# First tile's expert gather beside its own routing, in an encoder layer with retrieved experts

## What was changed

Of each sequence, the first tile is gathered beside its own routing. VectorE copies the first tile's part of a head's list straight into the tile's buffers in SBUF and signals `listed`; GpSimd waits for a head's list at a time. Each head of the routing has four slots for a group, and the first tile's groups run six slots behind (`OVER`); the last six of them stand behind the routing (`rest`). In sequence 1 the first six slots hold the last six groups of sequence 0's last tile. The sums of such a first tile are on PE, in banks O and XV. `attend(1)` so carries three tiles of sequence 0 (90 groups ahead of the routing where it carried 112), and three tiles of sequence 1 are left for the end. PE computes a head's queries and key scores one head ahead, and the query chunks are loaded one head further ahead. The norm of the next sequence's input moves behind the routing.

The hooks of attention and gates get new numbers and otherwise stay as they were; ScalarE's side follows VectorE's.

```diff
+def head_pairs(eng, tallies, per_turn, last=True):
+    yield 0
+    with turns(eng, HEADS // 2 - (1 if last else 2), tallies, per_turn) as i:
+        yield i + 1
+    if not last:
+        yield HEADS // 2 - 1
...
+    def of_head(turn, j, k):
+        return (3 * turn - 5, k + 1) if j else (3 * turn - 3, k)
...
+class RouteHooks:
+    def __init__(self, before, own, s):
+        self.before, self.own, self.tile = Hooks(before if s else None), Hooks(own), NT * s
+    def of_slot(self, i, b, k):
+        if isinstance(i, int) and i == 0:
+            if 4 * b + k < OVER:
+                return self.before, 0, GPT - OVER + 4 * b + k, self.tile - 1
+            return self.own, 0, 4 * b + k - OVER, self.tile
+        return self.own, 4 * i + 2 * b - OVER // 2, k, self.tile
+    def front(self, i, b, k):
+        hook, base, n, tile = self.of_slot(i, b, k)
+        if isinstance(base, int) and (base, n) == (0, 0):
+            hook.begin(tile)
+        hook.front(base, n, tile)
+    def back(self, i, b, k):
+        hook, base, n, tile = self.of_slot(i, b, k)
+        hook.back(base, n, tile)
+        if isinstance(base, int) and (base, n) == (0, GPT - 1):
+            hook.end(tile)
+    def back_from_begin(self, i, b, k):
+        hook, base, n, tile = self.of_slot(i, b, k)
+        if isinstance(base, int) and (base, n) == (0, 0):
+            hook.begin(tile)
+        self.back(i, b, k)
+    def rest(self):
+        for n in range(GPT - OVER, GPT):
+            self.own.front(0, n, self.tile)
+            self.own.back(0, n, self.tile)
+        self.own.end(self.tile)
...
-DIL_HOOKS = 11 * PAIRS - GPT
+OVER = 6
+DIFF_HOOKS = 3 * HEADS
+MERGE_HOOKS = DIFF_HOOKS + 11 * PAIRS - 2 * GPT
+GATE_HOOKS = MERGE_HOOKS + PAIRS
+OUT_HOOKS = GATE_HOOKS + 3 * C // 2
+POST_HOOKS = OUT_HOOKS + C // 2
+assert POST_HOOKS + 2 == GPT - OVER
...
-def gather_alone(eng, gather, tallies, per_turn):
-    begin, front, back, end = gather
-    seq = SEQS - 1
-    with turns(eng, NT // 2, tallies, per_turn) as i:
-        for b in range(2):
...
+def gather_alone(eng, gather_of):
+    for tile in range(NT * (SEQS - 1) + 1, NT * SEQS):
+        begin, front, back, end = gather_of(tile)
+        b = tile % 2
+        begin(tile, b)
...
-        SUMS = ((O, PV), (S[0], S[1]))
-        EVERY_SUM = {bank: 1 for pair in SUMS for bank in pair}
+        def sum_banks(tile):
+            return (O, XV) if tile % NT == 0 else ((O, PV), (S[0], S[1]))[tile % 2]
+        TILE_IN = [sum(16 if n % NT == 0 else 48 for n in range(tile % 2, tile + 1, 2)) for tile in range(SEQS * NT)]
+        def summed_on_pe(tile, n):
+            return n - (NT - 1) * GPT * (tile // NT)
...
                 query_chunks(0, 0)
-                with turns(sp, HEADS // 2 - 1, t, {"chunk": 4}) as i:
+                query_chunks(1, 1)
+                query_chunks(2, 0)
+                with turns(sp, HEADS // 2 - 2, t, {"chunk": 4}) as i:
                     for b in range(2):
-                        query_chunks(2 * i + b + 1, 1 - b)
                         store_record(2 * i + b, b)
+                        query_chunks(2 * i + b + 3, 1 - b)
+                store_record(HEADS - 4, 0)
                 query_chunks(HEADS - 1, 1)
+                store_record(HEADS - 3, 1)
                 store_record(HEADS - 2, 0)
...
+                tile = NT * s
+                pool.dma_start(h2_tile[:, tile % 2, :], h2_d[tile]).then_inc(tile_in[tile % 2], 16)
+                pool.wait_ge(listed, HEADS * s + 1)
+                gather_u(tile, 0, 0)
+                for r in range(3):
+                    gather_u(tile, 0, r + 1)
+                    gather_v(tile, 0, r)
+                pool.wait_ge(listed, HEADS * s + 2)
+                gather_u(tile, 0, 4)
+                own_loads(tile, s)
+                gather_v(tile, 0, 3)
+                with pool.Fori(1, HEADS - 1) as head:
+                    for r in range(3):
+                        gather_u(tile, head, r + 1)
+                        gather_v(tile, head, r)
+                    pool.wait_ge(listed, head + (HEADS * s + 2))
+                    gather_u(tile, head, 4)
+                    gather_v(tile, head, 3)
+                for r in range(3):
+                    gather_u(tile, HEADS - 1, r + 1)
+                    gather_v(tile, HEADS - 1, r)
+                    if r == 1:
+                        for j in range(2):
+                            pool.wait_ge(record_out[j], 16 * HEADS * (s + 1))
+                        tile_loads(tile + 1)
+                gather_v(tile, HEADS - 1, 3)
...
+                hook = RouteHooks(None, gather(NT * s), s)
+                def query(b, j):
+                    bank = (PA, XA)[j]
+                    chunk_landed(2 * b + j)
+                    pe.wait_ge(bank.emptied, used[bank].n)
+                    product(bank, lambda c: w[:, 2 * b + j, c * P:(c + 1) * P], lambda c: hT[:, c, :], C,
+                            first=(j == 0))
+                def key_scores(b, j):
+                    pe.wait_ge((PA, XA)[j].emptied, used[(PA, XA)[j]].n)
+                    pe.wait_ge(S[j].emptied, used[S[j]].n)
+                    for tile in range(NT):
+                        mm = pe.matmul(S[j][:, tile * P:(tile + 1) * P], qhalf[j][:, tile * P:(tile + 1) * P],
+                                       w[:, 2 * b + j, C * P:(C + 1) * P], start=True, stop=True)
+                        if (j, tile) == (1, 0):
...
+                query(0, 0)
+                query(0, 1)
+                key_scores(0, 0)
+                key_scores(0, 1)
+                for i in head_pairs(pe, t, {**IN4, PA: 2, XA: 2, S[0]: 2, S[1]: 2}, last=False):
+                    for b in range(2):
+                        final = isinstance(i, int) and 2 * i + b == HEADS - 1
+                        for j in range(2):
+                            if not final:
+                                query(1 - b, j)
+                            hook.back_from_begin(i, b, j)
+                            if not final:
+                                key_scores(1 - b, j)
+                        for k in range(2, 4):
+                            hook.back_from_begin(i, b, k)
...
+                hook.rest()
...
+                beside_route = RouteHooks(beside, alone(NT * s), s)
+                for i in head_pairs(dve, t, {S[0]: 2, S[1]: 2, "rec": 2, "step": 48}):
                     for b in range(2):
                         for j in range(2):
-                            hook.front(i * 2, 16 + 2 * b + j, 3)
-                            hook.back(i * 2, 16 + 2 * b + j, 3)
-                        for j in range(2):
+                            beside_route.front(i, b, j)
+                            beside_route.back(i, b, j)
...
+                        beside_route.front(i, b, 2)
+                        beside_route.back(i, b, 2)
...
+                        beside_route.front(i, b, 3)
+                        beside_route.back(i, b, 3)
...
+                        dve.tensor_copy(experts[:, 0, ds((2 * i + b) * K16, K16)], expert_f[:, 0:K16])\
+                            .then_inc(listed, 1)
...
+                        dve.tensor_scalar(shares[:, 0, ds((2 * i + b) * K16, K16)], gexp[:, 0:K16], grec[:, 0:1],
+                                          None, ALU.mult)
...
+                if s + 1 < SEQS:
+                    dve.wait_ge(x_in, 16 * (s + 2))
+                    normalise(oaT, oaT)
...
                 for j in range(2):
                     dve.wait_ge(stage_out[j], 16 * NT * (s + 1))
-                hook.end(3)
+                beside_route.rest()
```

More of the change, by code:

```diff
@@ L121, in key_tiles, with rounds @@
     return range(max(tile - 1, 0), min(tile + 2, NT))
[L124 to L129, removed]
+def rounds(written_out, eng, count, tallies, per_turn):
+    if written_out:
+        yield from range(count)
+    else:
+        with turns(eng, count, tallies, per_turn) as i:
+            yield i
+def head_pairs(eng, tallies, per_turn, last=True):
[4 more added lines that the diff above has]
+        yield HEADS // 2 - 1
 def heads_of_attention(eng, tallies, per_turn, head):
@@ L157, in front @@
             last = isinstance(group, int) and group == GPT - 1
-            pair = (NT * self.seq + tile) * GPT // 2 + base + k // 2
-            self.gather[1]((NT * self.seq + tile) * GPT + group, pair, group, k % 2, tile % 2, last)
+            pair = tile * GPT // 2 + base + k // 2
+            self.gather[1](tile * GPT + group, pair, group, k % 2, tile % 2, last)
     def back(self, base, k, tile):
@@ L163, in back, with end @@
             group = 2 * base + k
-            pair = (NT * self.seq + tile) * GPT // 2 + base + k // 2
-            self.gather[2]((NT * self.seq + tile) * GPT + group, pair, group, k % 2, tile % 2)
+            pair = tile * GPT // 2 + base + k // 2
+            self.gather[2](tile * GPT + group, pair, group, k % 2, tile % 2)
+    def end(self, tile):
+        if self.gather:
```

(98 more changed lines are left out.)

145 lines of the change are left out of this document (64 added, 81 removed).

## The computation

```python
def peer(h, w_query, sub_keys_1, sub_keys_2, expert_u, expert_v):     # TOK_CHUNK = 128 tokens, 8 heads, top 16
    xt = h.reshape((B * S) // TOK_CHUNK, TOK_CHUNK, D)                  # D = 1024, 128 x 128 experts
    def chunk(xc):
        q = (xc @ w_query).reshape(TOK_CHUNK, PEER_HEADS, 2, PEER_HALF)
        s1 = jnp.einsum('thd,hkd->thk', q[:, :, 0], sub_keys_1)
        s2 = jnp.einsum('thd,hkd->thk', q[:, :, 1], sub_keys_2)
        v1, i1 = lax.top_k(s1, PEER_TOPK)
        v2, i2 = lax.top_k(s2, PEER_TOPK)
        cand = (v1[..., :, None] + v2[..., None, :]).reshape(TOK_CHUNK, PEER_HEADS, PEER_TOPK * PEER_TOPK)
        vals, ids = lax.top_k(cand, PEER_TOPK)
        e1 = jnp.take_along_axis(i1, ids // PEER_TOPK, axis=-1)
        e2 = jnp.take_along_axis(i2, ids % PEER_TOPK, axis=-1)
        experts = e1 * N_KEYS + e2
        g = jax.nn.softmax(vals, axis=-1)
        u = jnp.take(expert_u, experts, axis=0)                         # 128 rows of 1024 for each token
        vv = jnp.take(expert_v, experts, axis=0)                        # and 128 more
        a = jax.nn.gelu(jnp.einsum('td,thkd->thk', xc, u), approximate=False) * g
        return jnp.einsum('thk,thkd->td', a, vv)
```

## Baseline

| | before |
|---|---|
| median of three runs | 4993.8 us |
| profiled execution | 4998.55 us, span 4996.7 us |
| granted TensorE clock, mean | 0.833 |
| PE busy | 3496.4 us (70%) |
| DVE busy | 2886.6 us (58%) |
| POOL busy | 2670.9 us (53%) |
| ACT busy | 1022.6 us (20%) |
| DMA moved | 1267.42 MB, mean 254 GB/s |
| the gathers' queue | 1084.36 MB |

### One profiled run, no edit

One profiled execution on the slowest core, in us unless ns is written; L12 is line 12 of the kernel. 1 busy time (PEld: TensorE's weight loads), 2 busy tenths in 40 slices (PEclk: granted clock), 3 DMA queues, 4 the chain that ended last, 5 costly groups with the idle time before them and its releaser, 6 DMA issues.

```text
span 4996.7 us, 37990 instructions
## 1 busy us (share of the span) xinstructions
PE 3496.4 (70%) x9014; PEld 1620.9 (32%) x9014; DVE 2886.6 (58%) x6434; ACT 1022.6 (20%) x2280; POOL 2670.9 (53%) x2857
## 2 busy tenths in 40 slices
PE   8999998976576677767379525325667776767676
PEld 2445553433233333333224212212222222222222
DVE  1342113028889998888888889994444444344433
ACT  1343231010033333333111011101111111111111
POOL 0000000000077767888878885327777777777776
PEclk9999998998787777877679757667888888888888
DMA  7222221231298889999989997539999999999998
GB/s 258 58 57 57 60 60 43 67 115 39 60 343 313 312 302 320 347 348 357 316 309 364 364 342 254 190 125 325 337 340 344 335 338 347 336 339 336 348 332 306
DMA packets 475547, 1267.42 MB, mean 254 GB/s; under 512 B 56729, under 2 KB 186169, under 8 KB 473121
## 3 DMA queue, kind: packets, MB, share of 16 engines
q0 software_dynamic: 298016, 1084.36, 59.6%
q1 hardware_dynamic: 175680, 176.51, 11.4%
q10 hardware_dynamic: 1728, 5.24, 0.3%
HBM read 1251.11 MB, written 14.84 MB: 253 GB/s over the span
## 4 chain that ended last, share of the span: by engine, by line
POOL 35%; issue 24%; DVE 22%; PE 15%; DMA 2%; ACT 2%; POOLq 1%; DVEq 0%; SPq 0%; ACTq 0%
POOL vrows L627 18%; POOL urows L615 12%; DVE vsum L1345 5%; PE bank_pv L680 4%; PE bank_pa L680 4%; DVE urows L1306 3%; POOL pad_p L594 2%; POOL experts_now L608 2%; PE bank_xv L680 1%; PE bank_xa L680 1%; DVE region L1510 1%; DMA vrows<-in_expert_v,experts_now 1%; DVE region L1682 1%; DVE region L1694 1%; DVE region L1684 1%
## 5 line engine op out<-in xcount | busy, mean ns | idle before, releaser
L1306 DVE CUSTOM_DVE_ANT_0 urows<-urows,h_tile 128x1024 f32<-128x1024 f32 x1024 | 1238.7, 1225 | 961.3 <-DMA urows<-in_expert_u,experts_now 943.7
L627 POOL DMA_INDIRECT vrows<-in_expert_v,experts_now x1024 | 1220.4, 1192 | 273.1 <-issue 239.7
L615 POOL DMA_INDIRECT urows<-in_expert_u,experts_now x1024 | 1100.3, 1074 | 319.1 <-issue 318.4
L680 PE MATMUL bank_pa<-hT,w 128*128 128x512 f32 x1792 | 853.2, 632 | 206.5 <-DMA w<-in_w_query 138.8
L603 POOL DMA_DIRECT2D experts_tile<-experts x8 | 5.0, 630 | 1422.7 <-DMA shares<-share 1422.7
L701 PE MATMUL bank_s<-vrows,vdiag 128*128 128x512 f32 x1024 | 554.9, 704 | 236.7 <-DMA vrows<-in_expert_v,experts_now 214.8
L1345 DVE SCALAR_TENSOR_TENSOR vsum<-vrows,weights,vsum 128x1024 f32<-128x1024 f32 x512 | 658.8, 1287 | 80.7 <-DMA vrows<-in_expert_v,experts_now 67.7
L680 PEld LDWEIGHTS bank_pa<-hT,w 128*128 128x128 f32 x1792 | 358.2, 204 | 670.7 <-issue 596.7
L701 PE MATMUL bank_o<-vrows,vdiag 128*128 128x512 f32 x512 | 322.6, 717 | 311.2 <-DMA vrows<-in_expert_v,experts_now 300.1
L701 PEld LDWEIGHTS bank_s<-vrows,vdiag 128*128 128x128 f32 x1024 | 226.1, 227 | 565.5 <-issue 432.0
L1035 ACT ACTIVATE vdiag<-ident,weights 128x128 f32<-128x128 f32 x512 | 166.5, 391 | 1152.7 <-DVE weights L1323 1113.9
(11 more groups left out here) (255 smaller groups left out, 3628.9 us busy)
## 6 DMA issues: line engine op xcount, KB each, us to landing
w<-in_w_heads SPq DMA_DIRECT2D x120, 512.0 KB, 6.7
w<-in_w_merge SPq DMA_DIRECT2D x48, 512.0 KB, 4.0
w<-in_w_query SPq DMA_DIRECT2D x32, 576.0 KB, 4.9
urows<-in_expert_u,experts_now POOLq DMA_INDIRECT x1024, 6.1
vrows<-in_expert_v,experts_now POOLq DMA_INDIRECT x1024, 6.3
urows<-in_w_ada SPq DMA_DIRECT2D x8, 1536.0 KB, 7.7
vrows<-in_w_ada SPq DMA_DIRECT2D x8, 1536.0 KB, 8.6
w<-in_w_out SPq DMA_DIRECT2D x16, 512.0 KB, 6.8
```

The costliest lines, as they stand in the source:

```text
L615: pool.indirect_dma_start(out=urows[:, h * GS + k, :], out_offset=None, in_=ins["expert_u"], in_offset=bass.IndirectOffsetOnAxis(ap=now[:, ...
L627: pool.indirect_dma_start(out=vrows[:, h * GS + k, :], out_offset=None, in_=ins["expert_v"], in_offset=bass.IndirectOffsetOnAxis(ap=now[:, ...
L680: mm = pe.matmul(out, lhsT(c), rhs(c), start=(c == 0), stop=(c == n - 1))
L1306: dve.tensor_tensor_reduce(urows[:, j, :], urows[:, j, :], h2_tile[:, b, :], 1.0, 0.0, ALU.mult, ALU.add, dots[:, p, k:k + 1]).then_inc(u_ ...
```

## A guess before measuring

Row gathers at 340 GB/s were taken to limit the kernel once they run. Second attention starting 265 us later, minus 260 there, minus 225 in second routing and lone stage, gives -220: 4775 us, range 4700 to 4880.

## Measured

New time over old: 0.9624, so faster.

| | before | after |
|---|---|---|
| median (four runs each) | 4994.8 us | 4804.8 us |
| ratio, 95% interval | | 0.9624 [0.9604, 0.9645] |
| span of the profiled execution | 4996.7 us | 4807.9 us |
| PE busy | 3496.4 us | 3674.3 us |
| DVE busy | 2886.6 us | 2719.2 us |

The change takes 190 us off, 3.8%; 4775 us (4700 to 4880) was predicted.

The account below looks back on a forecast made before the run.

Parts of the forecast that it names:

- The bound: Whole kernel: row gathers limit it at 340 GB/s alone, while the two routings move only 38 and 175 GB/s.
- Dots without sums on VectorE: Own tile's groups beside routing: with sums on PE, a group costs DVE 5.4 us instead of 10.6.
- A routing head: Routing head with four groups added: DVE needs 49 us, DMA 49 for rows plus about 7; 58 to 60 us taken.
- The term for weights: Routing head: weight loads take about 7 us of DMA beside 49 us for rows.
- the gaps that I had put on top: Routing head: small gaps where GpSimd waits for a head's list, within the 58 to 60 us.
- the six groups left over: End of the first sequence's routing: the first tile's last six groups take over 75 us.
- The relief of the second attention: Second attention carries 90 groups instead of 112, taking off 22 x 12 = 260 us.
- Second routing and lone stage: From 375 + 4 x 395 to eight heads of 59, 75 and 3 x 395, saving 220 to 235 us.
- The sum: Whole kernel: 265 - 260 - 225 = -220 us, giving 4775 us.
- The way to the other side: Routing heads: routing and gathers take turns, about 85 us a head, ending near 5145; chance of slower by over 0.5%: 0.04.

## Looking back

### Why the prediction came out nearly right, and where a step missed

**The main cause.** The time falls by 190 us because the last sequence's first tile is gathered while its own routing runs, on DMA time that lay idle, and no longer in the stage at the end, where the DMA engines are the busiest (94%, GpSimd 78%, PE 71%, VectorE 42%). With that tile alone put back behind its routing, and all else of the change kept, the kernel took 4987.2 us against 4988.9 for the kernel before (ratio 0.9998). By the traces, that tile's part lengthens the second routing by 165 us, from 295.7 to 460.8, and shortens what follows by 360.5. PE's queries a head ahead were still in that kernel, so they are not what brings the gain. The first sequence's part, on its own, brings nothing that is clear of noise: its gathers delay the second attention by 243.6 us, and the attention (151.2) and the second routing (94.9), relieved of 22 and 10 groups, give back 246. The attention's 151.2 is 16 us more than the 135.0 of the changed kernel, in dilated heads whose code is the same in both, and no run shows why.

**The bound.** I had said that gathers alone move 340 GB/s and that the two routings leave much of this idle. That held. Stretches of routing without gathers moved 34 to 38 GB/s; with them 250 to 300 us inside each routing move 344 to 346 at a DMA share of 0.95 to 0.96, as the lone stage does (344). For loads from HBM into SBUF issued by GpSimd, with one core at work, the Trainium skill ("DMA: Bandwidth & Descriptors", section Bandwidth) states 341 GB/s at 1 MB and 425 at 16 MB. The trace's 340 to 346 for gathers of 0.5 MB lies at the first figure, and the gate stage before, with weight loads beside the gathers, reached 361. No stage of this case shows the second, so the measured rate is what these gathers are to be reckoned with.

**Dots without sums on VectorE.** I had taken 5.4 us of VectorE for a group in place of 10.6, which keeps a head below its DMA time. This is needed for the gain. With the sums of both first tiles back on VectorE, the mean time from one head's list to the next was 65.8 and 68.4 us in the two routings instead of 50.3 and 53.3, VectorE was 94% busy, the DMA share fell to 0.75, and the kernel took 5019.9 us.

**A routing head.** I had taken 58 to 60 us for a head with four groups; it took 52 us in both sequences (310.7 and 312.1 us for six). The term for weights was too large. A head loads two chunks of 576 KB, 1.18 MB, which at 340 GB/s is 3.5 us and not 7; and the gaps that I had put on top, where GpSimd waits for a list, do not show, with the DMA engines 95 to 96% busy. Gathers (49) and weights (3.5) add up to the 52 us. So the second attention starts 242 us later and not 265: the six full heads took 311 us where I took 350, while the first two and the six groups left over took 16 us more than I took.

**The relief of the second attention: the step that failed.** I had said that 22 groups fewer take off 22 x 12 = 260 us. They took off 135. That sum prices every group by the DMA time of its rows, although the rows it rests on show VectorE as busy as the DMA engines there, and the stages were not alike. The hooks were not only renumbered: a differential head lost the group at its fourth query tile, the gates four of 16, projection, norm and stage copies ten of 16.

- Differential heads: eight groups fewer, 46.4 us less (512 to 465.6), 5.8 us a group. VectorE was the busiest engine there before, at 92%. Taking away a head's fourth group uncovered a wait of up to 5.3 us a head, in which PE, ScalarE and PE again finish the head before PE makes the next head's first scores for VectorE; such waits grew from 7.3 to 33.5 us over six heads. With the third group moved there the waits fell to 7.2 us, the kernel took 4775.2 us, 30 less, and a head 49.1 us for 53.9. From the 59.0 us before, that is 9.9 us for the group taken away, near the 10.6 us that it costs VectorE and not the 12.3 of its rows.
- Gates: from the first to the last product 178.3 us before and 168.3 after, though four of 16 groups are gone from their stage. In sequence 0, with no gathers beside them, they took 168.2 us. PE sets that stage: it is busy for all of it at full clock.
- Projection, norm and stage copies: ten groups fewer, 78 us less (217.1 to 138.9 from the last merge of gates to the last stage copy). That is 7.8 us a group, the most of these stages and still short of the 12 that I had used.
- Dilated heads: 44 groups before and after, 624 us both times.

The windows of the differential heads before and after (columns: length, busy us of PE, PEld, DVE, ACT, POOL, clock, DMA share, GB/s):

```profile
1454.80:1868.10 413.30, 275.06 (x810) 142.30 (x809) 379.70 (x667) 143.89 (x248) 301.86 (x300) 0.78 0.89 309
...
1686.70:2063.70 377.00, 265.57 (x805) 138.16 (x804) 314.10 (x585) 143.57 (x242) 239.61 (x231) 0.80 0.77 267
```

The window of the gate stage after shows what sets it (same columns):

```profile
2779.50:2947.80 168.30, 167.42 (x391) 73.79 (x389) 112.13 (x153) 28.38 (x38) 113.85 (x117) 1.00 0.90 339
```

and the same stage of sequence 0 in the kernel before, without gathers:

```profile
834.20:1002.40 168.20, 167.31 (x390) 73.72 (x388) 14.51 (x21) 12.21 (x17) 0.00 (x0) 1.00 0.23 67
```

**Second routing and lone stage.** I had taken 225 us off; 295.6 us came off, from the last stage copy on (2009.3 to 1713.7). Most of the difference lies in the kernel before, which I had short by 54 us (375 + 4 x 395 = 1955). Its routing took 390.6, and from its last list on it took 1618.7 for 1580. There the gathers could begin only when the lists had been stored and loaded, and right after the last list the DMA engines were not yet full:

```profile
3370.60:3400.00 29.40, 2.30 (x3) 1.18 (x4) 15.13 (x25) 3.46 (x9) 18.64 (x23) 0.50 0.73 238
```

At 238 in place of 340 GB/s these 29.4 us cost 9, by estimate; what the other 30 of the 39 us are is not shown. In the kernel after, the gathers are under way when the last list comes, and the 102 groups behind it took 1252.9 us, 12.3 each. The kernel after was only 18 us shorter than I took (1732). Its six full heads took 52 us instead of 59, but 87.6 us passed from the last stage copy to the first list, at a DMA share of 0.65, and the next head, two of whose groups were of the earlier tile with sums on VectorE (97% busy), took 61.1.

**The sum.** +242 - 135 - 296 = -189, for a forecast of +265 - 260 - 225 = -220. That the forecast total is close is luck in part: an error of 125 us in the attention met 94 us on the other side (23 from the earlier start of the attention, 71 from the second routing and the lone stage). The way to the other side, a head at 85 us because its routing and gathers take turns, did not come about: a head is 52 us, its DMA time.

**What the order of the chunks is worth.** The prediction gave no term for it. With the query chunks loaded one head later, in the order of the kernel before, the kernel took 4860.4 us, so 56 of the 190 us depend on this lead: PE waited 57.5 us in the first routing for query weights, up to 14.8 us at once, and 65.4 us in the second, up to 23.1, while the DMA engines were 90 and 85% busy. In the changed kernel no such wait shows.

Open: the second sequence's part without the first's was not tried, and each part's price is read from one trace of each kernel. The first's part takes ten groups with sums on VectorE out of the second routing, and whether the second tile would pay as much beside them is not shown.

### What to carry to other kernels

When a stage is bound by transfers, look for an earlier stage that leaves the DMA engines idle, and count what it costs there on the engine that bounds it: the same work paid off with its sums on PE and cost time with them on VectorE. Price what is taken away from a stage by that stage's own bound, read it against the same stage run without the work, and ask whether the work taken away had covered a wait. A load that shares the DMA engines with such a stream can need a lead longer than its usual landing time: here the median landing of a query chunk went from 4.9 to 7.2 us, and single waits for one reached 14.8 and 23.1 us once the lead was cut.

### What the runs showed of the hardware

TensorE's granted clock was higher where PE had more to do. In the same 300 us of the first routing it was 0.94 with PE 86% busy (257.72 us, sums on PE) and 0.65 with PE 29% busy (86.18 us, sums on VectorE). Of the two levels, 1.2 and 2.4 GHz, the first case was mostly at the upper and the second mostly at the lower (0.94 and 0.65 are means over the stretch). The query matmuls into bank PA had a mean of 592 ns in the first and 664 ns in the second, so the same products ran faster where the sums stood beside them:

```profile
L779 PE MATMUL bank_pa<-hT,w 128*128 128x512 f32 x80 | 35.1, 592 | 0.0
```

with the sums on PE, and with them on VectorE:

```profile
L779 PE MATMUL bank_pa<-hT,w 128*128 128x512 f32 x73 | 36.9, 664 | 0.0
```

In the stage at the end, where PE is about 70% busy, the clock is 0.85 in both kernels.
